# Convolution and query projections issued between attention steps, with a list scheduler setting the order on each engine

**Profile.** One profiled execution on the slowest core, in us unless ns is written; L12 is line 12 of the kernel. 1 busy time (PEld: TensorE's weight loads), 2 busy tenths in 40 slices (PEclk: granted clock), 3 DMA queues, 4 the chain that ended last, 5 costly groups with the idle time before them and its releaser, 6 DMA issues.

```text
span 3588.0 us, 46891 instructions; the slowest of 8 cores (3582.1 to 3588.0 us)
## 1 busy us (share of the span) xinstructions
PE 3070.1 (86%) x16168; PEld 1468.9 (41%) x16168; DVE 2208.7 (62%) x3491; ACT 1948.6 (54%) x3209; POOL 939.3 (26%) x1368
## 2 busy tenths in 40 slices
PE   5978888998997279999989788889989953899997
PEld 1421113564652036556434211236546410464563
DVE  3524446874854988568364244478568458882873
ACT  3359997551643276346144799866336234661551
POOL 0150001342441014424303300014424300243341
PEclk9999998999998579999989999989999976899999
DMA  6250006347455014754822400144664720249447
GB/s 146 40 119 13 1 1 91 60 73 127 77 91 92 0 24 77 114 87 77 127 47 64 98 1 0 29 68 77 98 103 75 118 44 1 46 74 153 97 70 149
DMA packets 114137, 255.73 MB, mean 71 GB/s; under 512 B 12656, under 2 KB 13680, under 8 KB 113904
## 3 DMA queue, kind: packets, MB, share of 16 engines
q0 software_dynamic: 93024, 214.48, 37.2%
q1 hardware_dynamic: 20880, 38.26, 3.7%
HBM read 458.73 MB, written 8.39 MB: 130 GB/s over the span
## 4 chain that ended last, share of the span: by engine, by line
PE 65%; DVE 14%; ACT 11%; issue 4%; DMA 4%; POOL 2%; SPq 1%; POOLq 0%; DVEq 0%; ACTq 0%
PE ps L431 65%; ACT sqb_49 L445 9%; DVE hT_44 L459 3%; DVE xT_43 L449 2%; DMA sin_105<-sinT 1%; DMA sin_66<-sinT 1%; SPq L489 1%; DVE sa_115 L449 1%; DVE sa_92 L449 1%; POOL tmp_56 L449 1%; DVE ev_112 L449 1%; DVE sb_93 L449 1%; DVE sb_116 L449 1%; DVE ev_119 L473 1%; DVE ev_96 L473 1%
## 5 line engine op out<-in xcount | busy, mean ns | idle before, releaser
L445 ACT ACTIVATE sqb_49<-ps,cst_48 128x1024 bf16<-128x1024 f32 x512 | 544.4, 1112 | 13.2 <-PE ps L431 3.4
L445 ACT ACTIVATE sqb_49<-ps 128x512 bf16<-128x512 f32 x232 | 125.9, 611 | 632.7 <-PE ps L431 632.7
L431 PE MATMUL ps<-sqb_49,ones_46 128*128 128x512 bf16 x512 | 230.6, 494 | 162.4 <-ACT sqb_49 L445 127.2
L431 PE MATMUL ps<-hT_44,w_78 128*128 128x344 bf16 (+1 forms) x1728 | 266.2, 313 | 9.8 <-DVE hT_44 L459 9.8
L431 PE MATMUL ps<-hT_44,w_80 128*128 128x344 bf16 (+1 forms) x1728 | 261.9, 311 | 13.3 <-DVE tmp_57 L459 13.3
L431 PE MATMUL ps<-hT_44,w_82 128*128 128x344 bf16 (+1 forms) x1632 | 251.3, 312 | 10.0 <-DVE hT_44 L459 10.0
L431 PE MATMUL ps<-hT_44,w_81 128*128 128x344 bf16 (+1 forms) x1632 | 247.6, 312 | 13.3 <-DVE tmp_53 L459 13.3
L431 PE MATMUL ps<-hT_44,w_79 128*128 128x344 bf16 (+1 forms) x1728 | 257.5, 308 | 0.0
L431 PEld LDWEIGHTS ps<-hT_44,w_78 128*128 128x128 bf16 x1728 | 168.6, 98 | 101.8 <-DVE hT_44 L459 15.6
L431 PEld LDWEIGHTS ps<-hT_44,w_80 128*128 128x128 bf16 x1728 | 168.6, 98 | 101.1 <-DVE tmp_57 L459 14.0
L431 PEld LDWEIGHTS ps<-hT_44,w_79 128*128 128x128 bf16 x1728 | 167.1, 97 | 84.5
(11 more groups left out here) (467 smaller groups left out, 5828.8 us busy)
## 6 DMA issues: line engine op xcount, KB each, us to landing
w_78<-w_up POOLq DMA_DIRECT2D x36, 512.0 KB, 5.1
w_79<-w_up POOLq DMA_DIRECT2D x36, 512.0 KB, 5.2
w_80<-w_up POOLq DMA_DIRECT2D x36, 512.0 KB, 5.1
w_81<-w_up POOLq DMA_DIRECT2D x34, 512.0 KB, 5.1
w_82<-w_up POOLq DMA_DIRECT2D x34, 512.0 KB, 5.1
xT_43<-xT SPq DMA_DIRECT2D x32, 256.0 KB, 15.6
w_71<-w_dn POOLq DMA_DIRECT2D x32, 256.0 KB, 10.6
w_72<-w_dn POOLq DMA_DIRECT2D x32, 256.0 KB, 10.8
```

Source lines behind the costliest of these rows:

```text
L431: self.P.add("pe", lambda e: e.matmul(out.ap, lhsT.ap, rhs.ap, start=start, stop=stop), reads=[lhsT, rhs], writes=[out])
L445: self.P.add("act", lambda e: e.activation(out=out.ap, in_=in_.ap, func=func, **kw), reads=reads, writes=[out])
```

**Old kernel.**

- time, median of 3 runs: 3603.32 us (3594.29 to 3710.32)
- span of the profiled execution, slowest core: 3588.0 us
- spans of the eight cores: 3582.1 to 3588.0 us
- mean granted clock of TensorE: 0.937 to 0.940 of full speed
- TensorE matmul busy: 3070.1 us (86%)
- VectorE busy: 2208.7 us (62%)
- ScalarE busy: 1948.6 us (54%)
- GpSimd busy: 939.3 us (26%)
- chain that ended last: TensorE 65%, VectorE 14%, ScalarE 11%, issue 4%, DMA 4%, GpSimd 2%

**Reference program.**

```python
def attn_shortconv_mixer(h, w_in, q_g, k_g, conv_w, w_out, tables):
    proj = h @ w_in  # (B,S,IN_DIM): q 512 | k 128 | v 128 | gate_b, gate_c, conv_in 512 each
    ...
    q = apply_axial_rope(rmsnorm(q.reshape(B, S, N_Q_HEADS, HEAD_DIM), q_g), tables)
    k = apply_axial_rope(rmsnorm(k.reshape(B, S, N_KV_HEADS, HEAD_DIM), k_g), tables)
    v = v.reshape(B, S, N_KV_HEADS, HEAD_DIM)
    attn_out = gqa_block_attention(q, k, v)                    # softmax(q k / 8) v, 8 heads on 2 kv heads
    conv_out = gate_b * dwconv3(gate_c * conv_in, conv_w)
    return jnp.concatenate([attn_out, conv_out], axis=-1) @ w_out

def conv_ffn(h, w_up, conv_w, w_down):
    up = dwconv3(h @ w_up, conv_w)              # (B,S,2*2816)
    u, gt = jnp.split(up, 2, axis=-1)
    return (jax.nn.gelu(gt, approximate=True) * u) @ w_down

def reference(...):
    for i in range(4):
        h = rmsnorm(x, g[0])
        mix = attn_shortconv_mixer(...) if i % 2 == 0 else pool_mixer(...)
        x = x + rmsnorm(mix, g[1])
        y = conv_ffn(rmsnorm(x, g[2]), ...)
        x = x + rmsnorm(y, g[3])
    return x
```

**Change tried.**

- The attention steps go by blocks of 512 queries (all four head pairs of a block, then the next block). Ahead of them only the keys, the values and the queries of the first block are made. The other queries, all of the convolution and the output projection of the first block become a generator of single matmuls; 2.75 of them are issued in each attention step, into two PSUM banks of their own.
- The rotary partner is made by a shuffle of partitions on VectorE in place of a second projection with permuted columns: the packed input weights have 18 chunks in place of 23. Some copies and scalings go from ScalarE to VectorE.
- The attention result is divided once for both heads, and from copies out of PSUM: the two PSUM banks that it is summed in are no longer doubled.
- The output projection of a block is fused with the norm behind it.
- The operations of the whole program are no longer executed in program order. A list scheduler walks them with a cost for each and gives every engine, at each time, the ready operation of the lowest rank; attention steps get a lower rank, and ScalarE's work for the interleaved matmuls goes ahead of the exps. Waits are worked out from that order.
- The weight ring shrinks from 22528 to 18432 bytes for each partition; the eight buffers for the results of a stage are tracked one by one.

```diff
@@ -115,22 +117,13 @@
     return cosT, sinT
 
 def pack_w_in(w):
-    def cols_for_heads(base, heads, perm):
-        cs = []
-        for h in heads:
-            idx = np.arange(64)
-            if perm:
-                idx = PERM64
-            cs.append(base + h * 64 + idx)
-        return np.concatenate(cs)
+    def cols_for_heads(base, heads):
+        return np.concatenate([base + h * 64 + np.arange(64) for h in heads])
 
     chunks = []
     for j in range(4):
-        chunks.append(cols_for_heads(0, [2 * j, 2 * j + 1], False))
-    for j in range(4):
-        chunks.append(cols_for_heads(0, [2 * j, 2 * j + 1], True))
-    chunks.append(cols_for_heads(512, [0, 1], False))
-    chunks.append(cols_for_heads(512, [0, 1], True))
+        chunks.append(cols_for_heads(0, [2 * j, 2 * j + 1]))
+    chunks.append(cols_for_heads(512, [0, 1]))
     for base in (768 + 512, 768 + 1024, 768):
         for c in range(4):
             chunks.append(base + c * 128 + np.arange(128))
...
+    def order(self):
+        ops = self.ops
+        n = len(ops)
+        succ = [[] for _ in range(n)]
+        left = [0] * n
+        for op in ops:
+            ps = set(op.edges) | set(op.deps)
+            left[op.idx] = len(ps)
+            for p in ps:
+                succ[p].append(op.idx)
+        engines = ("pe", "act", "dve", "pool", "sp")
+        ready = {e: Heap() for e in engines}
+        free = {e: 0.0 for e in engines}
+        out = {e: [] for e in engines}
+        table = None
+        dma_free = 0.0
+        events = Heap()
+        seq = itertools.count()
+        for op in ops:
+            if left[op.idx] == 0:
+                ready[op.eng].push((op.rank, op.idx))
+        now = 0.0
+        done = 0
+
+        def settle(i, only):
+            for q in succ[i]:
+                near = ops[i].eng == "pe" and ops[q].eng == "pe"
+                if near != only:
+                    continue
+                left[q] -= 1
+                if left[q] == 0:
+                    ready[ops[q].eng].push((ops[q].rank, q))
+
+        while done < n:
+            for e in engines:
+                if free[e] > now or not ready[e].a:
+                    continue
+                _, i = ready[e].pop()
+                op = ops[i]
+                out[e].append(op)
+                done += 1
+                start = op.begin = now
+                occ = op.cost
+                if op.table is not None and e == "act":
+                    if table != op.table:
+                        occ += 1400.0
+                    table = op.table
+                if op.is_dma:
+                    free[e] = start + 600.0
+                    dma_free = max(dma_free, start + 600.0) + op.cost
+                    end = dma_free + 1800.0
+                else:
+                    free[e] = start + occ
+                    end = free[e] + (190.0 if e == "pe" else 70.0)
+                events.push((free[e], next(seq), i, True))
+                events.push((end, next(seq), i, False))
+            if done >= n:
+                break
+            now = events.a[0][0]
+            while events.a and events.a[0][0] <= now:
+                _, _, i, only = events.pop()
+                settle(i, only)
+        return out
...
+
+def dve_ns(out, psum):
+    return (200.0 if psum else 160.0) + 1.042 * width(out)
+
+def pool_ns(out):
+    return 120.0 + 2.33 * width(out)
 
 class Sub:
...
@@ -442,12 +588,18 @@
             kw["scale"] = scale.ap
         else:
             kw["scale"] = float(scale)
-        self.P.add("act", lambda e: e.activation(out=out.ap, in_=in_.ap, func=func, **kw),
-                   reads=reads, writes=[out])
+        op = self.P.add("act", lambda e: e.activation(out=out.ap, in_=in_.ap, func=func, **kw),
+                   reads=reads, writes=[out], cost=act_ns(out, len(reads) - 1), table=TABLE.get(func))
+        op.rank = op.idx + self.P.bias + self.act_bias
+
+    def ew_ns(self, eng, out, ins):
+        if eng == "pool":
...
+    def shuffle(self, out, in_):
+        mask = [(k + 16) % 32 for k in range(32)]
+        self.P.add("dve", lambda e: e.stream_shuffle(out=out.ap, in_=in_.ap, mask=mask), reads=[in_], writes=[out],
+                   cost=dve_ns(out, False) + 60.0)
...
-    WRING_BYTES = 22528
+        return self.P.add(queue, lambda e: e.dma_start(out=dst_ap, in_=in_.ap), reads=[in_], dma=key, cost=width(in_) * 128 * 4 / 180.0)
+
+    WRING_BYTES = 18432
...
@@ -613,7 +772,7 @@
             self.prenorm_tile(gname, tt)
 
     def post_evac(self, ybank, n, d, gname, scale=None, on_act=False, comb=None):
-        evv = self.ev(d * 512, d * 512 + n)
+        evv = self.ev[d](0, n)
         sq = self.nsq()
         if scale is None:
...
@@ -719,7 +878,7 @@
     def ffn(self, li):
         P = self.P
         self.store_out = (li == self.layers[-1])
-        self.ev = P.alloc(8 * 512, F32, "ev")
+        self.ev = [P.alloc(512, F32, "ev") for _ in range(8)]
         actb = P.alloc(NFC * 1024, BF16, "act")
         fo = PL.off[f"fcw{li}"]
 
@@ -789,34 +948,37 @@
         e = li // 2
         self.prenorm_to_hT(f"g{li}_0")
         qT = P.alloc(4 * S, BF16, "qT")
-        self.ev = P.alloc_at(qT.off, 8 * 512, F32, "ev")
         kT = P.alloc(2 * S, BF16, "kT")
         VW = 16 * 2 * 128
         vaug = P.alloc(VW, BF16, "vaug")
         convT = P.alloc(4 * S, BF16, "convT")
-
-        def mixT(c0, c1, p0=0, p1=128):
-            if c0 < 4 * S:
-                kc = c0 // S
-                return self.ht(kc, c0 - kc * S, c1 - kc * S)if (p0 == 0 and p1 == 128) else \
-                    self.hT(kc * self.HW + 1 + (c0 - kc * S), kc * self.HW + 1 + (c1 - kc * S), p0, p1)
-            return convT(c0 - 4 * S, c1 - 4 * S, p0, p1)
-
+        late = P.sb_top
         z = P.alloc(S + 2, F32, "z")
-        tabs = [(P.alloc(512, F32, "cos"), P.alloc(512, F32, "sin")) for _ in range(1)]
+        ct = P.alloc(512, F32, "cos")
+        stb = P.alloc(512, F32, "sin")
+        P.sb_top = late
+        evs = [[P.alloc(512, F32, "ev") for _ in range(8)], [P.alloc_at(kT.off + k * 2048, 512, F32, "ev") for k in range(8)]]
+        so = PL.off[f"scw{e}"]
+        fill_banks = (6, 7)
+        lead_banks = (0, 1, 2, 3, 4, 5)
+        turn = [0, lead_banks]
+
+        def nb():
+            turn[0] += 1
+            return turn[1][turn[0] % len(turn[1])]
+
+        def mixT(kc, t0, t1):
+            if kc < 4:
+                return qT(kc * S + t0, kc * S + t1)
+            return convT((kc - 4) * S + t0, (kc - 4) * S + t1)
 
         def win_get(k):
             return self.w_get((lambda e_=e, k_=k: self.d_win[e_, k_]), 1024)
-        bset = [0]
-
-        def nb():
-            b = bset[0] % 6
-            bset[0] += 1
-            return b
 
         def proj(bank, wsl, t0, n=512):
             for kc in range(NCH):
                 self.mm(self.bank(bank, 0, n), wsl(kc * 128, kc * 128 + 128), self.ht(kc, t0, t0 + n), kc == 0, kc == NCH - 1)
+                yield
 
         oq = PL.off[f"gqrow{e}"]
         ok = PL.off[f"gkrow{e}"]
...
+        def tables(tt):
+            t0 = tt * 512
+            self.dma_in("sp", ct(0, 512), self.d_cos[:, t0:t0 + 512], "cos0")
+            self.dma_in("sp", stb(0, 512), self.d_sin[:, t0:t0 + 512], "sin0")
+
+        def rope(wsl, tt, gname, j):
+            t0 = tt * 512
+            b1, b3 = nb(), nb()
+            yield from proj(b1, wsl, t0)
+            sq = self.nsq()
+            self.act(sq(0, 512), self.bank(b1), AF.Square)
+            t1 = self.ntmp()
+            t2 = self.ntmp()
+            self.ts("dve", t1(0, 512), self.bank(b1), self.pc(gname), ALU.mult)
+            self.mm(self.bank(b3), self.blk(0, 128), sq(0, 512), True, True)
+            yield
+            r = self.rsqrt_bank(b3, 512, 1.0 / 64)
+            self.shuffle(t2(0, 512), t1(0, 512))
+            self.tt("dve", t1(0, 512), t1(0, 512), ct(0, 512), ALU.mult)
+            self.tt("pool", t2(0, 512), t2(0, 512), stb(0, 512), ALU.mult)
+            self.tt("pool", t1(0, 512), t1(0, 512), t2(0, 512), ALU.add)
+            if j is not None:
+                self.tt("dve", qT(j * S + t0, j * S + t0 + 512), t1(0, 512), r(0, 512), ALU.mult)
+                return
+            for g in range(2):
+                for oh in range(2):
+                    self.tt("dve", kT(g * S + t0, g * S + t0 + 512, oh * 64, oh * 64 + 64),
+                            t1(0, 512, g * 64, g * 64 + 64), r(0, 512, g * 64, g * 64 + 64), ALU.mult)
+
+        def values(wv, tk):
+            b = nb()
+            for kc in range(NCH):
+                self.mm(self.bank(b, 0, 128), self.ht(kc, tk * 128, tk * 128 + 128),
+                        wv(kc * 128, kc * 128 + 128), kc == 0, kc == NCH - 1)
+            for g in range(2):
+                o = (tk * 2 + g) * 128
+                self.act(vaug(o, o + 64), self.bank(b, g * 64, g * 64 + 64), AF.Copy)
+
+        def queries(tt):
+            tables(tt)
+            for j in range(4):
```

(336 more changed lines are left out.)

102 lines of the change are left out of this document (53 added, 49 removed).

**Effect.** Change in run time: -5.8%.

The changed kernel takes 3387 us (3387.46 and 3387.56 us), against 3594 and 3603 us before: a ratio of 0.942, 95% interval 0.939 to 0.944, 5.8% less. The median of its four executions is 3419.69 us (3387.46 to 3549.16), because in two of them one die ran at a lower clock; here and in the experiments the times compared are those of executions without this. Predicted had been 313. The median of 3419.69 us lies above the predicted range; 3387 us lies 13 us inside its upper end.

A forecast was written before the change was run, and what follows sets the result against it. ScalarE's exps were taken to limit attention, with TensorE room free. About 137 us less per layer, 275 for both, and perhaps 30 us at MLP stage ends gave 3290 us, 8 in 10 between 3190 and 3400 us.

The forecast's parts named there:

- Projections ahead of attention: Stage ahead of each layer's attention steps: only keys, values and one query block stay, 204 us becoming 45, 155 us less.
- The steps: Attention steps of each layer: with interleaved matmuls added they take 325 to 335 us, 45 to 50 more than before.
- a step needs about 0.65 us: TensorE in one attention step: packed score pair plus value pair hold it 0.65 us, leaving some 0.45 us free.
- the 124 us of interleaved matmuls: TensorE in a layer's attention steps: some 570 interleaved matmuls add 124 us to 166 us, 290 us in all.
- ScalarE with 305: ScalarE in a layer's attention steps: 12 query tiles of three activations add about 25 us beside the exps, 305 us.
- The stretch behind the steps: Output projection and norm after each layer's attention steps, 95 us before: about 30 us less.
- one block in four goes away and the norm is fused: Reason given for about 30 us less per layer in the 95 us of output projection and norm.
- The scheduler elsewhere: Outside attention: the scheduler may fill gaps at the MLP's stage ends, perhaps 30 us in all; dense MLP stretches unchanged.
- The strongest counter-case: Attention steps and MLP tiles: orders from wrong costs make in-order engines wait, 3700 us; chance of ending slower 0.04.

**Why the prediction was wrong on the size.**

The direction and the mechanism were right: work moved from ahead of attention into its steps, and the kernel got 5.8% faster (3387 us against 3594 to 3603). Predicted were 3290 us, a gain of 313; the gain measured was about 205, against the 3591 us that the kernel before took beside most of the experiments. The gain has two causes of equal size. The list scheduler put alone on the old kernel gives 3485 us against 3591, 106 us, none of it in the length of the first attention layer. The rest, about 98 us, is what the rebuilt attention layer gives under that scheduler: 55 us in the first layer by the two traces. Without the scheduler the rebuilt layer gives nothing: the kernel then takes 3684 us, ratio 1.025.

**Projections ahead of attention: 155 us less a layer were predicted; 152 were measured** (the first exp comes at about 105 in place of 257 us). Right.

**The steps: 45 to 50 us more a layer were predicted; 78 were measured** (279 to 357 us). This is the first step that failed: "a step needs about 0.65 us" of TensorE. In the changed kernel's trace the two score matmuls of 64 rows hold it for 0.32 us and the value pair for 0.52, 0.84 in all. The excess of 0.19 us in 256 steps is 49 us a layer. With the 124 us of interleaved matmuls, TensorE needs 215 + 124 = 339 us and is the limit, not ScalarE with 305; it stood idle for only 14 of the 357 us. The error was in reading the old trace: the 0.22 us of a pair was taken for free of side costs, though the value pair's 0.54 us there already had 0.11 us beyond two matmuls of 0.215. The kernel with scores over all 128 rows, in the same order, showed it: its cores took 3377 to 3388 us where their clock was not lowered, the same as with pairs of half height. In this stream, where every pair stands between matmuls of full height, the packing saves nothing (0.84 us a step against 0.86). The Trainium skill states in "TensorEngine Tiling (Array Packing)", section Key Properties, that changing the tiling mode, not only the tile, drains TensorE. By that rule, the trace agrees, with about 0.1 us at each of two changes a step; the trace also has a weight load of 0.10 us there that starts only together with its matmul, and no run tells a drain from this load. The Trainium skill's section Theoretical Speedup, in "TensorEngine Tiling (Array Packing)", gives up to twice the speed for 64 rows; here the changes took all of it.

**The stretch behind the steps: 30 us less a layer were predicted; 21 more were measured** (99 to 120 us). This is the second step that failed, "one block in four goes away and the norm is fused", and with 51 us a layer the dearest. Three parts of it are shown.

- The first block did not go away. Its output projection, last in line between the steps, had to share a TensorE that was already the limit, and did not end with them: its residual adds run from 481 to 495 us, behind the last exp at 461. With only that projection between the steps the stretch took 90 us, 30 less than the 120 and 9 less than before.
- Eight residual adds for each of the other three blocks went to GpSimd, where they took 13 to 14 us beside VectorE's multiplies; the same adds on VectorE made the kernel 27 us faster, 3359 to 3363 us, some 13 us a layer. How much of that is the order, worked out anew for that kernel, is open.
- About 10 us of it is work of the MLP that the scheduler makes early, so no loss.

What remains was only argued: fusing ties each tile's statistics, norm and adds into one chain, and TensorE stands at a statistics matmul (once for 5.67 us) ahead of projections that were ready.

**The scheduler elsewhere: 30 us less were predicted; about 95 were measured** (205 less 55 for each of two layers), and 106 with the scheduler alone. The pooling mixer gives most, about 28 us each of two times: it is bound by VectorE (164 of 198 us busy before, 153 of 170 after), and the idle part is what the new order fills. The first MLP's halves are 10 and 5 us shorter, mostly because the MLP's first matmuls are made ahead of 582 us, where its first half is taken to begin. The prediction had looked for gaps on TensorE alone. That this term came out 65 us better than predicted was luck: without it the two failed steps would have put the kernel at about 3450 us, above the range.

**The strongest counter-case** held that in-order engines would wait in every step. It had the right mechanism, but for the recorded order, not for the computed one: in program order the steps take 462 us. Its price was also added up wrong: 0.5 us in 512 steps and 0.25 us in a thousand groups are 506 us on top of 3290, 3796 us and not 3700.

**Interleaving itself** is worth about 37 us a layer: with queries and convolution made ahead of the steps, the cores whose clock was not lowered took 3449 to 3464 us.

**What to carry to other kernels.**

Before work is put into the gaps of a matmul stream, measure from start to start what each kind of matmul holds when packed, changes of array height included; half-height pairs between full-height matmuls may save nothing, as here (0.84 us against 0.86). An order computed for all engines can be worth as much as a rewritten stage (106 us here), also where nobody looked, as in the pooling mixer, which is bound by VectorE. Interleaved work needs such an order, and should end before its host does: what spilled over here ran behind the steps and cost about 30 us a layer.

**What the runs showed of the hardware that was not expected.**

- Two matmuls of 64 rows and 512 columns on the two halves of the array held TensorE for 0.32 us, and the full-height pair ahead of them for 0.52 in place of 0.43; with full-height scores every pair took 0.43. The step was 1.29 against 1.30 us.
- A GpSimd add of 128x512 float32, 1.25 us alone, took 5.25 us when it started beside VectorE's multiplies of two SBUF operands each, of which six more followed without a gap; the eight ran through in 4.89 us. In another block of the same layer the same two sets of instructions took turns: multiplies of 1.75 us in place of 0.68, adds of 1.7 us, and the eight multiplies took 11.32 us. In both cases the first add began 0.17 us after VectorE's second multiply; what decides between the two is open. The Trainium skill describes the contention in "SBUF — State Buffer", section "SBUF: two separate sides", as an exclusive lock of the shared ports, held for a whole instruction. The block in which they took turns agrees with that; in the other GpSimd was kept out over a whole run of VectorE's instructions, not for one of them.
- Two kernels with full-height scores that differ only in the scheduler's cost for one matmul in a step took 3422 to 3427 us (a cost of about 216 ns) and 3387 us (10 ns). The truer cost gave the worse order.
